# One streaming encoder step: masks of the recurrent stage added on VectorE, and the last normalisation joined to the expert stage

## What was changed

In the recurrent stage the mask matmul L1096 goes. The maxima (four matmuls) are written to `pM` as soon as VectorE has read the bank's former contents (`diff_ready`), ahead of the wait for the totals. VectorE gets a new function `differences`: four instructions per tile that write W = (pM - gate) + mask. ScalarE then takes one exponential over all four heads in place. `operands` is called two tiles ahead, after the output and before the weighted scores, and twice ahead of the loop.

`phase_finish` goes. Its work is appended to the programs of the engines in `phase_moe`, unchanged but for the names and for y, which becomes a ring of six buffers in the place of the down weights; GpSimd's wait for the scatters stands at the end of its own program.

```diff
+                def differences(t):
+                    dve.wait_ge(max_ready, t + 1)
+                    if t >= 2:
+                        dve.wait_ge(num_ready, t - 1)
+                    for p, e in every_two:
+                        h = 2 * p + e
+                        ins = V.scalar_tensor_tensor(W[:, t % 2, e, p, :], pM[:, 2 * e + p, :], gate[:, slot(t), h:h + 1],
+                                                     cols(m, "future" if t < NT else "foreign"), ALU.subtract, ALU.add)
+                    ins.then_inc(diff_ready, 1)
...
                 operands(0)
+                operands(1)
...
+                differences(0)
                 weighted_keys(0)
                 weighted_scores(0)
                 for t in range(TT):
-                    if t + 1 < TT:
-                        operands(t + 1)
...
                     if t + 1 < TT:
+                        differences(t + 1)
                         weighted_keys(t + 1)
                     output(t)
+                    if t + 2 < TT:
+                        operands(t + 2)
                     if t + 1 < TT:
                         weighted_scores(t + 1)
...
                 def weights(t):
-                    act.wait_ge(max_ready, t + 1)
-                    if t >= 2:
-                        act.wait_ge(num_ready, t - 1)
-                    for p, e in every_two:
-                        ins = A.activation(W[:, t % 2, e, p, :], pM[:, 2 * e + p, :], ACT.Exp, scale=-1.0,
-                                           bias=gate[:, slot(t), 2 * p + e:2 * p + e + 1])
-                    ins.then_inc(w_ready, 1)
+                    act.wait_ge(diff_ready, t + 1)
+                    Wt = W[:, t % 2, :, :, :].rearrange("a e p t -> a (e p t)")
+                    A.activation(Wt, Wt, ACT.Exp, scale=-1.0).then_inc(w_ready, 1)
...
                 def cell_fronts(t):
                     if t:
+                        pe.wait_ge(diff_ready, t)
+                    for p, e in every_two:
+                        mm = T.matmul(pM[:, 2 * e + p, :], over(M[:, slot(t), 2 * p + e:2 * p + e + 1], [P, P]), ident)
+                    mm.then_inc(max_ready, 1)
+                    if t:
                         pe.wait_ge(tot_ready, t)
-                    T.matmul(pM, ident, over(cols(m, "future" if t < NT else "foreign").unsqueeze(1), [P, HB, P]),
-                             start=True, stop=False, skip_group_check=True)
-                    for p, e in every_two:
-                        mm = T.matmul(pM[:, 2 * e + p, :], over(M[:, slot(t), 2 * p + e:2 * p + e + 1], [P, P]), ident,
-                                      start=False, stop=True, skip_group_check=True)
-                    mm.then_inc(max_ready, 1)
                     for p, e in every_two:
                         mm = T.matmul(mA(e, p), bk_(e, p, q_cols(t)), bq(e, p, q_cols(t)))
                     mm.then_inc(qk_ready, 1)
```

In `phase_moe` (the last stage's functions are those of `phase_finish`, with the ring):

```diff
+        YB = 6
+        z, y = m.at("z", [P, TT, D], m.TMO + 2048), m.at("y", [P, YB, D], m.TMO + 2048 + RING * KD * 2 * DE * 4)
...
+                for t in range(TT):
+                    sp.wait_ge(out_ready, t + 1)
+                    sp.dma_start(d["y"][t * P:(t + 1) * P, :], y[:, t % YB, :]).then_inc(y_out[t % YB], 16)
+                for u in range(YB):
+                    sp.wait_ge(y_out[u], 16 * ((TT - u + YB - 1) // YB))
...
+                for u in range(2):
+                    pool.wait_ge(ys_out[u], 16 * (SLOTS // 2))
...
                 rows(R - 1, 1, True)
+
+                own = Chain(dve, dve_own)
+
+                def centre(t):
...
+                    if t >= YB:
+                        dve.wait_ge(y_out[t % YB], 16)
...
+                nc.vector.memset(eps[:, :], EPS / ALPHA ** 2).then_inc(eps_ready, 1)
+                dve.wait_ge(gb2_in, 16)
...
 PHASES = [phase_norm_in, phase_project, phase_recurrent, phase_dsa,
-          phase_out_route, phase_moe, phase_finish]
+          phase_out_route, phase_moe]
```

More of the change, by code:

```diff
@@ L662, in phase_recurrent @@
             sem(n) for n in "scanned exps_ready kd_ready oper_ready att_ready attm_ready kdT_ready kdT_copied g_inter o_ready o_copied g_upd g_state g_done".split())
-        max_ready, qk_ready, kT_ready, w_ready, kw_ready, pm_ready, m_inter, num_ready, m_upd, m_state, m_done, tot_ready, n_copied = (
-            sem(n) for n in "max_ready qk_ready kT_ready w_ready kw_ready pm_ready m_inter num_ready m_upd m_state m_done tot_ready n_copied".split())
+        max_ready, diff_ready, qk_ready, kT_ready, w_ready, kw_ready, pm_ready, m_inter, num_ready, m_upd, m_state, m_done, tot_ready, n_copied = (
+            sem(n) for n in "max_ready diff_ready qk_ready kT_ready w_ready kw_ready pm_ready m_inter num_ready m_upd m_state m_done tot_ready n_copied".split())
         spans = [(0, 512), (512, 1024), (1024, ALL)]
@@ L1893, in phase_moe @@
         x, xT, ys = al("x", [P, 2, D]), al("xT", [P, 2, KD, P]), al("ys", [P, 2, D])
-        m.gb2, m.z = al("gb2", [P, 2, D]), m.at("z", [P, TT, D], m.TMO + 2048)
-        m.gb2_in, m.z_in = nc.alloc_semaphore("pa_gb2_in"), [nc.alloc_semaphore(f"pa_z_in{t}") for t in range(TT)]
+        gb, junk, eps = al("gb2", [P, 2, D]), al("junk", [P, D]), al("eps", [P, 1])
+        mean, var = al("mean", [P, TT, 2]), al("var", [P, TT, 2])
+        YB = 6
+        z, y = m.at("z", [P, TT, D], m.TMO + 2048), m.at("y", [P, YB, D], m.TMO + 2048 + RING * KD * 2 * DE * 4)
+        gb2_in, z_in, y_out = sem("gb2_in"), [sem(f"z_in{t}") for t in range(TT)], [sem(f"y_out{u}") for u in range(YB)]
+        dve_own, eps_ready, sum_ready, mean_ready, squares_ready, std_ready, out_ready = (sem(n) for n in (
+            "dve_own eps_ready sum_ready mean_ready squares_ready std_ready out_ready").split())
         pT = ctx.enter_context(nc.psum_tensor("p9_T", [P, KD, P], F32))
@@ L1902, in phase_moe @@
         x_in = [sem(f"x_in{u}") for u in range(2)]
-        ys_out = m.ys_out = [nc.alloc_semaphore(f"pa_ys_out{u}") for u in range(2)]
+        ys_out = [sem(f"ys_out{u}") for u in range(2)]
         R = SLOTS // 2
@@ L2022, in _, with final @@
                 rows(R - 1, 1, True)
+                own = Chain(dve, dve_own)
+                def centre(t):
+                    dve.wait_ge(sum_ready, t + 1)
+                    own.link(nc.vector.tensor_scalar(mean[:, t, 0:1], mean[:, t, 0:1], 1.0 / D, None, ALU.mult))
+                    nc.vector.tensor_scalar(mean[:, t, 1:2], mean[:, t, 0:1], -1.0, None, ALU.mult).then_inc(mean_ready, 1)
+                    if t >= YB:
+                        dve.wait_ge(y_out[t % YB], 16)
+                    own.link(nc.vector.scalar_tensor_tensor(y[:, t % YB, :], z[:, t, :], mean[:, t, 0:1], gb[:, 0, :], ALU.subtract, ALU.mult))
+                def final(t):
+                    dve.wait_ge(std_ready, t + 1)
+                    own.link(nc.vector.reciprocal(var[:, t, 1:2], var[:, t, 1:2]))
+                    nc.vector.scalar_tensor_tensor(y[:, t % YB, :], y[:, t % YB, :], var[:, t, 1:2], gb[:, 1, :], ALU.mult, ALU.add).then_inc(out_ready, 1)
+                nc.vector.memset(eps[:, :], EPS / ALPHA ** 2).then_inc(eps_ready, 1)
+                dve.wait_ge(gb2_in, 16)
+                for t in range(TT):
+                    centre(t)
+                    if t:
+                        final(t - 1)
+                final(TT - 1)
             @block.scalar
@@ L2067, in _, with total, deviation @@
                 step(R - 1, 1, True)
+                def total(t):
+                    act.wait_ge(z_in[t], 16)
+                    nc.scalar.activation(junk[:, :], z[:, t, :], ACT.Identity, accum_out=mean[:, t, 0:1]).then_inc(sum_ready, 1)
+                    act.wait_ge(sum_ready, t + 1)
+                def deviation(t):
+                    act.wait_ge(mean_ready, t + 1)
+                    nc.scalar.activation(junk[:, :], z[:, t, :], ACT.Square, bias=mean[:, t, 1:2],
+                                         accum_out=var[:, t, 0:1]).then_inc(squares_ready, 1)
+                    act.wait_ge(squares_ready, t + 1)
+                    nc.scalar.activation(var[:, t, 1:2], var[:, t, 0:1], ACT.Sqrt, bias=eps[:, 0:1], scale=1.0 / D).then_inc(std_ready, 1)
+                act.wait_ge(eps_ready, 1)
+                total(0)
+                for t in range(TT):
+                    if t + 1 < TT:
+                        total(t + 1)
+                    deviation(t)
             @block.tensor
@@ L2138, in _ @@
                 down(R - 1, 1)
[L2141 to L2197, removed]
-                    act.wait_ge(mean_ready, t + 1)
-                    nc.scalar.activation(junk[:, :], z[:, t, :], ACT.Square, bias=mean[:, t, 1:2],
-                                         accum_out=var[:, t, 0:1]).then_inc(squares_ready, 1)
-                    act.wait_ge(squares_ready, t + 1)
-                    nc.scalar.activation(var[:, t, 1:2], var[:, t, 0:1], ACT.Sqrt, bias=eps[:, 0:1], scale=1.0 / D).then_inc(std_ready, 1)
```

(6 more changed lines are left out.)

4 lines of the change are left out of this document (2 added, 2 removed).

## The computation

```python
def mlstm_block(carry, q, k, v, ig, lf):
    C0, n0, m0 = carry
    b = jnp.cumsum(lf, axis=1)
    logw = jnp.where(causal, b[:, :, None] - b[:, None, :] + ig[:, None, :], -jnp.inf)
    log_prev = b + m0[:, None]
    m = jnp.maximum(log_prev, logw.max(axis=2))
    w = jnp.exp(logw - m[:, :, None])
    sp = jnp.exp(log_prev - m)
    qk = jnp.einsum('bthd,bshd->btsh', q, k) * w
    num = jnp.einsum('btsh,bshv->bthv', qk, v) + sp[..., None] * jnp.einsum('bhvd,bthd->bthv', C0, q)
    ...
# trunk, last line of the layer
h = layer_norm(ALPHA * h + moe(h, ...), ln2_g, ln2_b)
```

## Where the time went without the edit

| | us |
|---|---|
| three runs, median | 1478.74 |
| lowest and highest | 1478.01, 1479.09 |
| the profiled execution | 1481.08 |
| its span, first to last instruction | 1479.3 |
| busy: TensorE, weight loads, VectorE, ScalarE, GpSimd | 1252.4, 695.3, 812.7, 453.1, 398.7 |

### One profiled run, no edit

One profiled execution on the slowest core, in us unless ns is written; L12 is line 12 of the kernel. 1 busy time (PEld: TensorE's weight loads), 2 busy tenths in 40 slices (PEclk: granted clock), 3 DMA queues, 4 the chain that ended last, 5 costly groups with the idle time before them and its releaser, 6 DMA issues. The chain is left out here.

```text
span 1479.3 us, 18510 instructions
## 1 busy us (share of the span) xinstructions
PE 1252.4 (85%) x6043; PEld 695.3 (47%) x6044; DVE 812.7 (55%) x1911; ACT 453.1 (31%) x872; POOL 398.7 (27%) x460
## 2 busy tenths in 40 slices
PE   4899897999997388896877788999947999999960
PEld 3455454555554256674545557455533333333320
DVE  7159997699999333315989942222461332222326
ACT  6211114121111321202545453111214444444416
POOL 0011110106377120004846200544111233322220
PEclk9999997799998567755898899999957999999995
DMA  9300000000110200003000000544342888978363
GB/s 367 112 15 1 0 0 1 1 28 29 37 34 1 59 0 1 1 4 143 1 2 1 1 1 19 199 158 155 116 169 72 256 255 272 332 217 258 71 185 128
DMA packets 35772, 136.88 MB, mean 93 GB/s; under 512 B 9658, under 2 KB 12266, under 8 KB 30842
## 3 DMA queue, kind: packets, MB, share of 16 engines
q1 hardware_dynamic: 28218, 108.77, 19.8%
q0 software_dynamic: 7488, 27.27, 7.9%
HBM read 101.22 MB, written 34.80 MB: 92 GB/s over the span
## 5 line engine op out<-in xcount | busy, mean ns | idle before, releaser
L436 PE MATMUL p<-hT,p_wfm 128*128 128x512 f32 (+1 forms) x624 | 207.0, 495 | 2.1 <-PEq L106 2.1
L2088 PE MATMUL p_G<-p_wgu,p_xT 128*64 x416 | 185.0, 597 | 0.5 <-ACT p_xT L2032 0.5
L2090 PE MATMUL p_G<-p_high_gu,p_xT 128*64 128x512 f32 x416 | 184.9, 597 | 0.0
L450 PE MATMUL p<-p_wtm,hT 128*128 128x399 f32 (+1 forms) x480 | 170.8, 516 | 6.8 <-ACT p_relu L531 6.8
L436 PEld LDWEIGHTS p<-hT,p_wfm 128*128 128x128 f32 x624 | 105.5, 192 | 103.9 <-issue 103.9
L450 PEld LDWEIGHTS p<-p_wtm,hT 128*128 128x128 f32 (+1 forms) x480 | 88.0, 185 | 87.5 <-issue 18.0
L589 DVE MAX8 p_top<-p_score 128x8 f32<-128x272 f32 (+5 forms) x165 | 115.9, 703 | 12.1 <-DVE p_score L591 6.5
L2042 ACT COPY p_high_gu<-p_wgu 128x1024 f32 x104 | 101.0, 1042 | 38.7 <-issue 36.3
L591 DVE MATCH_REPLACE8 p_score<-p_top,p_score 128x272 f32<-128x272 f32 (+5 forms) x165 | 112.7, 683 | 0.0
L1952 POOL DMA_INDIRECT sum_rows<-p_ys,p_dest_of x26 | 55.2, 2123 | 198.0 <-DVE p_ys L1991 198.0
L2088 PEld LDWEIGHTS p_G<-p_wgu,p_xT 128*64 128x64 f32 x416 | 55.1, 137 | 109.9 <-issue 109.9
(11 more groups left out here) (431 smaller groups left out, 2170.8 us busy)
## 6 DMA issues: line engine op xcount, KB each, us to landing
p_wgu<-in_w_gu SPq DMA_DIRECT2D x16, 2048.0 KB, 9.3
p_wd<-in_w_down SPq DMA_DIRECT2D x16, 1024.0 KB, 12.4
p_wfm<-in_w_fm SPq DMA_DIRECT2D x13, 512.0 KB, 3.5
p_wtm<-in_w_tm SPq DMA_DIRECT2D x8, 598.5 KB, 16.4
p_x<-in_x SPq DMA_DIRECT2D x9, 512.0 KB, 9.1
h_rows<-p_x SPq DMA_DIRECT2D x9, 512.0 KB, 15.8
p_h<-h_rows SPq DMA_DIRECT2D x9, 512.0 KB, 3.4
h_rows<-p_h SPq DMA_DIRECT2D x9, 512.0 KB, 2.7
```

The lines of the kernel that those rows point to most:

```text
L436: mm = nc.tensor.matmul(ps[3 * u + c][:, 0:b - a], w[:, u, k, :], m.hT[:, k, a:b], start=k == 0, stop=k == KD - 1)
L450: mm = nc.tensor.matmul(bank["tokens", n][0:rows, 0:TG], stream, m.wtm[:, k, g * TG:(g + 1) * TG], start=k == 0, stop=k == KD - 1)
L2088: nc.tensor.matmul(pG[u][low, :], xT[:, u, k, low], wgu[:, ds(slot, 1), k, :].rearrange("p a n -> p (a n)"), start=k == 0, stop=k == KD - 1)
L2090: mm = nc.tensor.matmul(pG[u][high, :], xT[:, u, k, high], high_gu[:, u, k, :], start=k == 0, stop=k == KD - 1)
```

## A guess before measuring

It took a 12 us barrier before the last stage and TensorE's tile-by-tile work in the recurrent stage as bounds. Gains of 12.0 and 21.5 us (25.5 less 4.0 for the clock) gave 1478.7 - 33.5 = 1445 us; range 1437 to 1460.

## Measured

Faster: a run takes 1.7% less time than it did.

The changed kernel takes 1454.10 us (median of four executions, 1453.82 to 1455.96) where the kernel before, run on the same chip beside it, takes 1478.38. The ratio is 0.9834, 95% interval 0.9809 to 0.9858: 24.3 us less. The prediction's range holds that, but its own case (1440 to 1452) does not, and of the 33.5 us forecast 9 are missing.

What follows compares the result with a forecast made beforehand.

Steps and rivals of the forecast that it cites:

- its own case: Whole kernel: the forecast's terms hold and the time is 1440 to 1452 us; chance 0.66.
- The end: Last stage joined to the expert stage: the barrier wait before the memset goes, 12.0 us gained.
- rival (c): Last stage: its first tiles still wait for the scatter's landing, so the end gives 0.9 us only, 1456 us; chance 0.07.
- The waits on TensorE: Recurrent tile: mask matmul's 1.87 us and totals' 0.59 go; of the 0.86 us gap before the scores 0.30 stays.
- the two order terms: Recurrent stage: maxima ahead of totals saves 0.59 us eight times (4.7); operands two tiles ahead saves 0.57 seven times (4.0).
- VectorE's differences: Recurrent tile: four instructions take 1.06 us, between 0.76 and 1.9, nearly all hidden where VectorE waited for the keys.
- The exponential of 512 columns: Recurrent tile, ScalarE: one exponential takes between 0.37 and 1.14 us, hidden behind VectorE's work, so it costs nothing.
- Rival (d): Recurrent stage: slower, as VectorE's differences hold up the scores; at 1.2 us each the whole gain goes, 1481 us; chance 0.05.
- The clock term: Recurrent stage: four of eight tiles lose a full-clock stretch, two more than before, giving back 4.0 us.
- a lost stretch: Recurrent tile: one stretch of full clock missing, priced at 2.0 us.
- rival (a): Recurrent stage: clock falls, hardly rises; one stretch lost in all tiles 1452 us, both 1470; chance 0.13 beyond the own case.
- Rival (b): Recurrent stage: the clock stays at 2.4 GHz, tiles take 8.3 us, 1421 us in all; chance 0.09.

Runs made afterwards that it cites:

- tail_only: The kernel before with only the last stage moved inside the expert stage, recurrent stage as before: 1468.07 us, ratio 0.9918.
- mask_extra: The changed kernel with the mask matmul run again ahead of the maxima, which overwrite its result; VectorE still adds the masks: 1453.16 us, ratio 0.9821.
- maxima_first: The kernel before with the joined last stage and only mask and maxima moved ahead of the wait for the totals: 1461.33 us, ratio 0.9879.
- operands_early: The kernel before with the joined last stage and only the operands made two tiles ahead: 1457.82 us, ratio 0.9858.
- order_again: The program of order_only run again, on one chip with a repeat of the changed kernel: 1444.19 us, ratio 0.9769.
- order_only: The changed kernel with masks added on TensorE and four exponentials, as before the change; new order and joined last stage kept: 1450.15 us, ratio 0.9790.

## Review

### Why the prediction was right in part and wrong in one term

*The end* was right: forecast 12.0 us, 12.1 in the two stages together and 12.1 by tail_only's ratio. The tiles of z were there, the ring of six y buffers held nobody up, and rival (c), 0.9 us of gain, falls.

*The waits on TensorE* were right. The mask matmul and the 0.59 us for the totals are gone from every tile; ahead of the scores some 0.26 us are left in three tiles (forecast 0.30 in each), nothing in the rest. That the rest have none is the slower clock's doing, which brings TensorE there later: with the mask matmul back and the clock at 0.75, mask_extra waits there in seven tiles, 1.9 us in all, 0.27 each, as forecast. maxima_first and operands_early measure the two order terms at 4.2 and 5.0 us in eight tiles, forecast 4.7 and 4.0.

*VectorE's differences* were right: 1.13 us for four (forecast 1.06, bounds 0.76 and 1.9), hidden in the wait for the keys. The exponential of 512 columns takes 0.63 us, between its bounds, and is hidden. Rival (d) falls.

*The clock term failed.* The step reads "I take four of eight tiles with a lost stretch, two more than before: 2 x 2.0 = 4.0 us given back". By the forecast's durations eight tiles would take 109.5 - 8 x 1.87 - 8 x 0.59 - 7 x 0.57 = 85.9 us at an unchanged clock; they took 99.8. So the clock term measures 14 us, not 4. The price of a lost stretch was about right, 14 / 8 = 1.75 us, but every one of the eight tiles lost one: by the mean clocks they had 2 x 0.22 x 109.5 = 48 us at 2.4 GHz before and have 2 x 0.10 x 99.8 = 20 now, and the missing 28 are some eight times the 3.41 us of the short stretch above. Tile by tile, six had a mean of 0.75 or more and two 0.62, now six have 0.64 or 0.65 and two 0.50. The prediction did expect "a rise in most tiles, but a later one", and that came; it then priced the later rise at nothing. But the stretch that follows the later rise is 3.41 us where it was 6.83, so that a later rise costs as much as a lost stretch. The tiles of 14.59 and 13.96 us at 0.50 are what it named as the sign of rival (a). The prediction saw the reason ("L1096 stood ahead of every rise") and set it down as rival (a), with 0.13. That rival's first price, one stretch lost in all tiles, was 97.6 us for the eight and 1452 in all; measured were 99.8 and 1454. It outweighed (a) with "L1099 and L1103 stay": they do stay, but without L1096 the rise comes only behind them, and in two tiles not at all. mask_extra shows it from the other side: L1096 as pure waste brings the clock back to 0.75. That the time still lies in the stated range is owed to the range's width; it is 2 us beyond the forecast's own case.

So of the three things that the recurrent stage's change does, two gave the gain (the maxima ahead of the totals, the operands two tiles ahead), and the third, the masks on VectorE, cost: order_again, which leaves it out, is 10 us faster than the change on the same chip. In the profiled eight tiles 4.3 us of this are shown to be the mask matmul's clock (mask_extra, with VectorE's differences left in place, has the 95.5 us and the 0.75 of order_only). The rest comes with the better course of the clock that order_again met, 90.22 us at 0.81. Its five executions had a span mean of 0.892 to 0.898; mask_extra and order_only, both on another chip, had 0.890 to 0.893. Whether the masks on VectorE, the chip or chance keeps a kernel from that course is open, and so is why one execution of a program gets more full-clock time than another.

Rival (b), full clock throughout, drew on the rule in the Trainium skill (TensorE: Matmul & The Clock Gate, section Why this matters for your kernels) that long idle gaps between bursts send the clock back. The trace after speaks against it as the whole story: in the tile from 579.99 the windows show TensorE busy for 13.79 of 13.96 us, and the clock is at half throughout.

### What to carry to other kernels

Work on TensorE that looks like pure cost may be what holds its clock: before taking a dense matmul out of a stage whose granted clock swings between its two levels, price the stage with a stretch of full clock lost in every tile, and put the matmul back as waste to see. Try the steps of a change singly, and profile more than one execution where the clock swings: here two of three carried the gain, and the version with those two and the joined last stage was the fastest. The expert stage ended in a scatter, and the last stage waited for its landing at the barrier; appending the last stage's program to each engine's own gave all of that wait back, 12 us.

### What was not expected of the hardware

Adding a matmul made TensorE's busy time shorter: 97.64 us without the mask matmul, 92.21 with it, over the same eight tiles. And the same program takes different courses of the clock: order_only 0.75 and 95.55 us, order_again 0.81 and 90.22; the changed recurrent stage 0.60 and 0.57. The Trainium skill (TensorE: Matmul & The Clock Gate, section Part 1: The HAM clock gate) states that the point at which the clock rises varies from run to run, because the gate does not start its watch with the kernel. These runs agree that it varies, and here that is worth 4 to 5 us in eight tiles; the reason no run here shows. Two groups of matmuls issued in turns, 32 rows and 128 rows deep, took as long as one after the other (5.19 and 5.16 us).
